# A three-term fp32r decoder layer: the matmul operand rows of h and of the FFN product get another stride and start address

**Profile.** The page is one execution under the profiler, slowest core; times in us unless marked ns, Lnnn a source line. Parts: engine busy times, 40 slices in busy tenths (PEclk is TensorE's granted clock), DMA queues, the critical chain, the costliest instruction groups (busy, mean ns, idle before and its releaser), DMA issues.

```text
span 1552.4 us, 32031 instructions
## 1 busy us (share of the span) xinstructions
PE 1522.6 (98%) x12354; PEld 1506.3 (97%) x12354; DVE 894.8 (58%) x1057; ACT 692.9 (45%) x761; POOL 75.4 (5%) x145
## 2 busy tenths in 40 slices
PE   8999999999988999999999999999999999999997
PEld 8999999999988889999999999999999999999996
DVE  8646555756656434676665656654444656556554
ACT  7444444434444334444454444443333444444452
POOL 2000001001230000010000000000000000000000
PEclk9999999999999999999999999999999999999998
DMA  8867676556897636555577777775555666666552
GB/s 274 274 184 247 180 225 184 159 151 197 261 240 207 203 125 201 170 171 181 173 253 237 230 220 235 248 242 170 178 180 175 175 189 179 174 187 191 185 178 97
DMA packets 145139, 307.77 MB, mean 198 GB/s; under 512 B 10144, under 2 KB 10272, under 8 KB 144560
## 3 DMA queue, kind: packets, MB, share of 16 engines
q1 hardware_dynamic: 139120, 268.73, 56.3%
q0 software_dynamic: 5952, 38.12, 7.6%
HBM read 301.39 MB, written 26.38 MB: 211 GB/s over the span
## 4 chain that ended last, share of the span: by engine, by line
PE 94%; DVE 2%; DMA 2%; issue 1%; ACT 1%; SPq 0%; DVEq 0%; ACTq 0%
PE acc L923 31%; PE acc L924 30%; PE acc L925 30%; DMA raw<-w_in 2%; DVE w_lo L554 1%; PE side L1062 1%; ACT w_hi L356 1%; PE side L1016 1%; PE side L995 1%; DVE yg L900 0%; PE side L1007 0%; ACT sq L392 0%; DVE tf L809 0%; PE side L982 0%; DVE tf L813 0%
## 5 line engine op out<-in xcount | busy, mean ns | idle before, releaser
L554 DVE TENSOR_TENSOR w_lo<-raw,w_hi 128x1024 fp32r<-128x1024 f32 x503 | 616.7, 1235 | 541.6 <-ACT w_hi L356 539.4
L356 ACT ACTIVATE w_hi<-raw 128x1024 fp32r<-128x1024 f32 x503 | 529.4, 1058 | 735.6 <-PE acc L925 672.7
L923 PE MATMUL acc<-h_hi,w_hi 128*128 128x264 f32 x2872 | 822.9, 287 | 6.5 <-DVE gate_a L731 3.7
L925 PE MATMUL acc<-h_hi,w_lo 128*128 128x264 f32 x2872 | 817.0, 284 | 0.5 <-issue 0.5
L924 PE MATMUL acc<-h_lo,w_hi 128*128 128x264 f32 x2872 | 817.3, 285 | 0.0
L923 PEld LDWEIGHTS acc<-h_hi,w_hi 128*128 128x128 f32 x2872 | 540.5, 188 | 9.3 <-DVE gate_a L731 4.3
L925 PEld LDWEIGHTS acc<-h_hi,w_lo 128*128 128x128 f32 x2872 | 540.7, 188 | 0.8 <-issue 0.8
L924 PEld LDWEIGHTS acc<-h_lo,w_hi 128*128 128x128 f32 x2872 | 540.7, 188 | 0.1
L923 PE MATMUL acc<-f_hi,w_hi 128*128 128x264 f32 x704 | 201.1, 286 | 2.8 <-issue 2.8
L925 PE MATMUL acc<-f_hi,w_lo 128*128 128x264 f32 x704 | 201.0, 286 | 0.0
L924 PE MATMUL acc<-f_lo,w_hi 128*128 128x264 f32 x704 | 200.5, 285 | 0.0
(11 more groups left out here) (188 smaller groups left out, 851.0 us busy)
## 6 DMA issues: line engine op xcount, KB each, us to landing
raw<-w_in SPq DMA_DIRECT2D x183, 512.0 KB, 3.8
raw<-w_ffn_in SPq DMA_DIRECT2D x176, 512.0 KB, 4.3
raw<-w_ffn_down SPq DMA_DIRECT2D x88, 512.0 KB, 3.9
raw<-w_out SPq DMA_DIRECT2D x32, 512.0 KB, 4.6
s_kv<-cache POOLq DMA_DIRECT2D x16, 1020.0 KB, 9.0
raw<-w_conv_out SPq DMA_DIRECT2D x16, 512.0 KB, 4.2
raw<-w_attn_out SPq DMA_DIRECT2D x8, 512.0 KB, 3.9
s_kv<-cache POOLq DMA_DIRECT2D x8, 508.0 KB, 4.9
```

The lines of the kernel that those rows point to most:

```text
L356: act.activation(w_hi[:, s % RING], raw[:, s % RING], ACT.Copy).then_inc(hi_ready, 1)
L554: dve.tensor_tensor(w_lo[:, s % RING], raw[:, s % RING], w_hi[:, s % RING].bitcast(F32), ALU.subtract).then_inc(lo_ready, 1)
L923: pe.matmul(out, w_hi[:, slot, k, cols], backwards(m_hi[:, kt + k, :]), start=first and k == 0, stop=False)
L925: mm = pe.matmul(out, w_lo[:, slot, k, cols], backwards(m_hi[:, kt + k, :]), start=False, stop=last and k == 1)
```

**Old kernel.**

| | before |
|---|---|
| median of 3 runs | 1550.62 us (1548.86 to 1551.59) |
| profiled execution, its own time | 1554.01 us |
| its span | 1552.4 us |
| TensorE matmul busy | 1522.6 us (98%) |
| VectorE busy | 894.8 us (58%) |
| ScalarE busy | 692.9 us (45%) |
| GpSimd busy | 75.4 us (5%) |
| TensorE in the chain that ended last | 94% |
| mean granted clock of TensorE | 0.994 of full speed |

**Task.**

```python
h = rmsnorm(x, norm_mix)
parts = jnp.split(h @ w_in, IN_SPLITS, axis=-1)       # u, b, c, q/k/v of 3 groups, two gates
branch_a = (b_gate * conv_y) @ w_conv_out
branch_b = att.reshape(n, t, ATT_W) @ w_attn_out
x = x + (sigmoid(gate_a) * branch_a + sigmoid(gate_b) * branch_b) @ w_out
h = rmsnorm(x, norm_ffn)
up, gate = jnp.split(h @ w_ffn_in, 2, axis=-1)
gate, ffn_state = causal_dwconv(gate, ffn_prev, ffn_conv_w)
x = x + (silu(gate + ffn_conv_b) * up) @ w_ffn_down
```

**Modification.** The pairs `h_hi`/`h_lo` and `f_hi`/`f_lo` are allocated with rows of 288 elements (1152 bytes, 9 x 128), of which the kernel uses the first 264, and the first row begins at 32 modulo 128; so every row does. No matmul, copy or transfer is added or left out, and the code that reads and writes the rows is as before. `tap_tmp`, 1408 bytes per partition that GpSimd uses early for the convolution states, moves to where `sgath` and `srow` lie later, and GpSimd waits for its own earlier sum before it writes `sgath`. Everything placed behind h moves to a higher address.

```diff
+ROW = 288
...
+        def place_rows(name, n):
+
+            off = cursor[0] + (32 - cursor[0]) % 128
+            cursor[0] = off + 4 * n * ROW
+            return nc.alloc_sbuf_tensor_at(name, [P, n, ROW], F32R, offset=off)[:, :, 0:T]
...
-        h_hi = place("h_hi", [P, KT, T], F32R)
-        h_lo = place("h_lo", [P, KT, T], F32R)
+        h_hi = place_rows("h_hi", KT)
+        h_lo = place_rows("h_lo", KT)
...
-        tap_tmp = place("tap_tmp", [P, FT, BATCH])
...
+        tap_tmp = place("tap_tmp", [P, FT, BATCH], at=cursor[0])
         sgath = place("sgath", [P, 3, NG * HEADS * BATCH])
...
-        f_hi = place("f_hi", [P, TILES * PAIRS_A, T], F32R)
-        f_lo = place("f_lo", [P, TILES * PAIRS_A, T], F32R)
+        f_hi = place_rows("f_hi", TILES * PAIRS_A)
+        f_lo = place_rows("f_lo", TILES * PAIRS_A)
...
             pool.wait_ge(roped, 2 * NG)
+            pool.wait_ge(base_ready, 2)
```

**Outcome.** About level: a run takes 0.27% less time than it did.

Side by side the kernel before took 1553.55 us (median of 12 runs) and the kernel after 1549.24 us (1545.62 to 1554.20, 12 runs). The ratio is 0.9973 with an interval of 0.9962 to 0.9984: 0.27% faster, which is 4.2 us (2.5 to 5.9). The median of before is 2.9 us above the one of the first three runs, so 2.9 of the 4.2 us between the forecast of 1545.0 us and the measured 1549.24 us are a shift of the base. The forecast gain was 5.6 us.

The account below looks back on a forecast made before the run. The prediction took TensorE, busy for 98% of the span, to bound the kernel. It counted 5.6 us of a possible 9.9 us (8616 x 1.0 ns + 2112 x 0.6 ns) as gain: 1545.0 us, range 1537 to 1553 us.

Parts of the forecast that it names:

- the pace gain: Matmuls on h and f: shorter distances between starts, up to 9.9 us less, of which 5.6 us were counted.
- a new wait: Whole kernel: besides the distance between matmul starts, the only thing said to be able to move the end.
- the waits it started with: TensorE's matmuls on h: said to wait for other engines for only a few microseconds in all.
- The unevenness: FFN up-projection: 24 matmuls at 122.9 ns each, the next 24 at 120.4 ns; partly ascribed to the start address.
- traffic: Chunks on h: other engines' accesses, likely part of the unevenness and staying; hence 5.6 us counted of 9.9 us.
- Its 121.0 ns for f: Matmuls on f: 51 take 6.17 us, 121.0 ns each, giving 0.6 ns to gain on each of 2112.
- The step that failed: Matmuls on h and f: if 32 modulo 128 is the fast start, all go at 120.4 ns, 9.9 us less.
- no way to much more than 9.9 us: Matmuls on h and f: every start is already in the mix, and its fastest chunks are at 120.4 ns.
- the writers of h and f stay off the path: Copies and subtractions writing h and f: element counts stay the same, so not on the path.
- The other side: All 10728 matmuls at up to 122.9 ns: 17 us more, 1568 us; half is 1559 us; slower by over 0.2%: chance 0.14.

**Why the prediction had the direction right and the pace gain too large.**

- **What bounds it.** The prediction said that only the distance between matmul starts, or a new wait, can move the end. For the distance this held: TensorE is busy for 98% of the span before and after, and a layout that slowed the matmuls on h from 121.40 to 122.79 ns lengthened the kernel by 0.73%, 11.3 us (7.5 to 15.2), where its 8616 matmuls on h and 2112 on f give 8616 x 1.39 - 2112 x 0.22 ns = 11.5 us. It left out that the waits it started with could become shorter; in the profiled pair they did.
- **The unevenness.** It took part of the difference between chunks of 24 matmuls (122.9 against 120.4 ns each) for an effect of the start address and expected another part to be traffic. The cycle is address: before, chunks on h repeated 2908, 2902, 2953, 2890 ns, and with the two rows of every chunk put at 192 and 224 modulo 256 all took 2947 ns, at 0 and 32 all took 2893 ns. No part of it was traffic that stays: after the change the same chunks all took 2907 ns. Its 121.0 ns for f came from 51 matmuls, little more than two chunks of a cycle of four; all of f is at 121.33 ns.
- **The step that failed.** The prediction took 32 modulo 128 for the fast start, at which all matmuls would go at 120.4 ns; that would be 9.9 us, of which it counted 5.6 us. Starts do not sort modulo 128. Before, chunks whose rows start at 192 and 224 modulo 256 ran at 123.1 ns and those at 64 and 96, the same modulo 128, at 121.2 ns; those at 0 and 32 ran at 120.4 ns and those at 128 and 160 at 120.9 ns. A stride of 1152 bytes, 4.5 x 256, puts the rows of every chunk at 160 and 32, and that pair runs at 121.16 ns on h against a mean of 121.40 ns before, and f goes from 121.33 to 121.15 ns. The term is 8616 x 0.24 + 2112 x 0.18 ns = 2.4 us, in place of 5.6 us. The change removes the slow chunks of 2953 ns, and gives up the fast ones of 2890 ns. That the whole gain of 4.2 us came as near to 5.6 us as it did is luck, since only 2.4 us of it are what the step was to bring.
- **The main cause of the measured 0.27%** (4.2 us, 2.5 to 5.9) is the new start addresses of the rows of h and f: the mean distance of the matmul starts fell from 121.40 to 121.16 ns on h and from 121.33 to 121.15 ns on f, which is 2.4 us of the 4.2. Moving the temporary alone gave a ratio of 0.9999 (0.9985 to 1.0013), h at 121.40 ns as before. A repetition of the whole change gave 0.9975 (0.9960 to 0.9990), with h at 121.16 ns again. The remaining 1.8 us stay open. The second measurement, 3.9 us, lies above the pace too, so they need not be chance; neither interval separates them from it clearly, and the interval for moving the temporary alone has room for them. In the profiled pair the gate_a and conv_out stages took 5.5 us less after, with 3.2 us less of waits between 440 and 520 us, but these stages vary from trace to trace by 7.4 us. The clock is not the reason: the half-clock spell that is missing there is made up by a longer one later, and the mean granted clock is 0.994 in both.
- **The rest.** The prediction saw no way to much more than 9.9 us, and none was found. Rows at 0 and 32 modulo 256 for both h and f have a pace worth 8.2 us and took 1548.50 us, ratio 0.9964 (0.9948 to 0.9981), 5.6 us; a stop of TensorE of 2.24 us in the last down-projection, which the kernel before does not have, is part of the difference in the profiled execution. That the writers of h and f stay off the path held: VectorE was busy for 894.8 and 895.0 us, ScalarE for 692.9 and 693.3 us. The other side, a slow start for all rows, exists, at 192 and 224 modulo 256, where h alone took the kernel to 1562.58 us.
- **The base.** The first three runs of before had a median of 1550.62 us, the 12 beside the change 1553.55 us. With a gain of 4 us a base that moves by 2.9 us shifts the end as much as the mechanism does.

**What to carry to other kernels.**

When TensorE is the limit, measure the distance between starts of the same matmul in successive chunks, not its mean duration, and sort it by where the moving rows start modulo 256: a cycle of the chunk times with the length of the address cycle points to an address effect before anything is changed. It does not prove one: here the ring of weight slots had the same length, and it took chunks that pair rows and slots differently, or moved rows, to tell them apart. Look for the pair of addresses that is fast in the trace you have, and allocate so that every chunk gets that pair; here one fixed remainder modulo 128 gave 121.16 ns, between the fast pair and the slow one. A gain of half a per cent in pace need not arrive in full, as 5.6 of 8.2 us did here; time it against a base taken beside it.

**What the runs showed of the hardware.**

- For 264 fp32r columns read from the last to the first, with a weight load of 128 x 128 at each matmul and a granted clock of 1.00, the mean distance of starts depends on the start of the moving rows: 120.6 ns at 0 and 32 modulo 256, 121.2 ns at 160 and 32, 122.8 ns at 192 and 224. That is 1.8% between the best and the worst of the three.
- Weights put 32 bytes later changed which of six matmuls are slow (123.3, 120.0, 120.8, 120.9, 123.3, 118.4 ns to 120.8, 122.5, 120.0, 120.8, 122.5, 120.1 ns) and left the mean at 121.1 ns. The Trainium skill, "TensorE: Matmul & The Clock Gate", section "Step-by-step: what each phase is for", states that TensorE reads moving data and weights through two independent ports, so that loading the next weights takes no read bandwidth from the running matmul. The unchanged mean is in keeping with it, but no run here leaves the loads out, so none shows it. The changed pattern shows that the weights' address has a part in which matmul is slow; by what way is open.
- The Trainium skill, "SBUF — State Buffer", section "Specifications (TRN2)", gives lines of 16 bytes, with a penalty for each crossing. All rows here are 1056 bytes, or 66 such lines, and start on a whole one, so that rule makes all the layouts equal; they differ by up to 1.8%.
- A stop of TensorE of two to three microseconds can be followed by a clock at half its speed, 1.2 GHz, and need not be. With h and f at 0 and 32, after a stop of 2.24 us in the last down-projection the matmuls lengthened from 0.28 to 0.42 us within 1.4 us of its end, for a spell of 3.4 us. With h alone at 0 and 32 the same stop, 2.23 us, was followed by none: the mean granted clock of the 12 us around it was 1.00, against 0.86. Before, the window from 440 to 520 us had a mean granted clock of 0.96 with two such spells, after 0.98 with one.
